# Weights stored chunk by chunk, gathered rows moved to the output products, one-hots made per token

**Profile.** The page is one execution under the profiler, slowest core; times in us unless marked ns, Lnnn a source line. Parts: engine busy times, 40 slices in busy tenths (PEclk is TensorE's granted clock), DMA queues, the critical chain, the costliest instruction groups (busy, mean ns, idle before and its releaser), DMA issues.

```text
span 1748.8 us, 18701 instructions
## 1 busy us (share of the span) xinstructions
PE 1652.9 (95%) x6876; PEld 1157.0 (66%) x6876; DVE 1136.4 (65%) x2464; ACT 222.2 (13%) x486; POOL 621.6 (36%) x536
## 2 busy tenths in 40 slices
PE   8999999989999689999999889999999999999996
PEld 7788878977555475788888666666666666343442
DVE  4442167120378759999965998787685686666663
ACT  2201034101121002211102221110010010000000
POOL 2000000000157823544562333665565446554320
PEclk9999999999999898999999999999999999999998
DMA  9615300874389966998996778999999999999993
GB/s 293 198 53 153 101 7 1 256 244 138 116 308 389 394 241 252 326 371 336 385 390 247 208 214 297 409 408 409 410 410 410 410 399 409 410 409 409 403 342 108
DMA packets 211910, 510.53 MB, mean 292 GB/s; under 512 B 14519, under 2 KB 109752, under 8 KB 210500
## 3 DMA queue, kind: packets, MB, share of 16 engines
q0 software_dynamic: 74672, 271.55, 40.5%
q1 hardware_dynamic: 137148, 237.79, 38.2%
HBM read 497.71 MB, written 16.29 MB: 294 GB/s over the span
## 4 chain that ended last, share of the span: by engine, by line
PE 82%; DMA 11%; DVE 6%; issue 1%; ACT 1%; ACTq 0%
PE ps L713 80%; DMA arena<-in_u_cols_dram 4%; DMA arena<-in_w_in_dram 3%; DMA arena<-in_v_tab_dram 3%; DVE arena L1559 1%; PE ps L725 1%; DMA arena<-in_w_o_dram 1%; DVE arena L1563 1%; DVE arena L1640 1%; DVE hotg L1563 1%; DVE arena L1574 1%; DVE arena L1251 0%; DVE arena L1248 0%; ACT arena L1014 0%; DMA arena<-in_mem_dram 0%
## 5 line engine op out<-in xcount | busy, mean ns | idle before, releaser
L713 PE MATMUL ps<-arena 128*128 128x256 f32 (+6 forms) x5752 | 1464.9, 416 | 62.2 <-issue 16.5
L713 PEld LDWEIGHTS ps<-arena 128*128 128x128 f32 (+2 forms) x5752 | 995.8, 188 | 519.9 <-issue 279.4
L675 POOL DMA_INDIRECT arena<-in_u_tab_dram,experts x256 | 319.2, 1247 | 708.2 <-DVE dots L1574 359.2
L1600 DVE SCALAR_TENSOR_TENSOR arena<-arena,coef 128x1024 f32<-128x1024 f32 x240 | 309.2, 1288 | 108.3 <-DMA arena<-in_v_tab_dram,experts 107.5
L1574 DVE CUSTOM_DVE_ANT_0 arena<-arena 128x1024 f32<-128x1024 f32 x256 | 313.0, 1224 | 99.2 <-DMA arena<-in_u_tab_dram,experts 98.8
L687 POOL DMA_INDIRECT arena<-in_v_tab_dram,experts x256 | 292.0, 1141 | 179.3 <-DVE arena L1600 120.1
L1014 ACT ACTIVATE arena<-ps 128x256 f32<-128x256 f32 (+2 forms) x204 | 85.3, 421 | 677.4 <-PE ps L713 642.6
L1014 ACT ACTIVATE arena<-ps,bT 128x128 f32<-128x128 f32 (+2 forms) x68 | 36.6, 538 | 307.0 <-PE ps L713 306.9
L713 PE MATMUL ps<-hT_low,w_high 128*128 128x512 f32 x160 | 63.1, 394 | 0.6 <-DVE hT_low L1300 0.6
L713 PE MATMUL ps<-hT_high,w_high 128*128 128x512 f32 x160 | 63.0, 394 | 0.0
L713 PE MATMUL ps<-hT_high,w_low 128*128 128x512 f32 x160 | 62.9, 393 | 0.0
(11 more groups left out here) (136 smaller groups left out, 699.7 us busy)
## 6 DMA issues: line engine op xcount, KB each, us to landing
arena<-in_u_cols_dram SPq DMA_DIRECT2D x128, 512.0 KB, 6.8
arena<-in_v_tab_dram SPq DMA_DIRECT2D x128, 512.0 KB, 6.8
arena<-in_w_in_dram SPq DMA_DIRECT2D x37, 1024.0 KB, 6.2
arena<-in_w_o_dram SPq DMA_DIRECT2D x8, 1024.0 KB, 8.1
arena<-in_w_pq_dram SPq DMA_DIRECT2D x8, 1024.0 KB, 5.3
gates_kept<-arena SPq DMA_DIRECT2D x16, 512.0 KB, 4.0
arena<-gates_kept SPq DMA_DIRECT2D x8, 1024.0 KB, 10.1
beta_copies<-beta_rows SPq DMA_DIRECT2D x1, 4608.0 KB
```

The costliest lines, as they stand in the source:

```text
L675: nc.gpsimd.indirect_dma_start(out=u_ring[:, n % ROWS, :], out_offset=None, in_=u_tab[0], in_offset=bass.IndirectOffsetOnAxis(ap=experts[: ...
L713: return nc.tensor.matmul(dst, lhsT, rhs, start=start, stop=stop, skip_group_check=True)
L1600: nc.vector.scalar_tensor_tensor(out=y_acc, in0=row, scalar=by, in1=y_acc, op0=ALU.mult, op1=ALU.add).then_inc(v_used, 1)
```

**Old kernel.**

| what | value |
|---|---|
| median of three runs | 1750.04 us |
| the profiled execution: time, span | 1750.58 us, 1748.8 us |
| TensorE (PE) busy | 1652.9 us, 95% |
| VectorE (DVE) busy | 1136.4 us, 65% |
| HBM traffic | 510.53 MB, mean 292 GB/s |
| DMA packets | 211910, of them 109752 under 2 KB |
| granted TensorE clock, mean | 0.985 |

**Computes.**

```python
z = h @ w_in + b_in                       # 1024 x 6400: Fourier, dilated q/k/v, memory q, 3 branch gates
gates = sigmoid(z[..., COL_C_END:])       # three gates of width 1024
merged = gates[0]*y_a + gates[1]*y_b + gates[2]*y_c     # y_i = branch_i @ w_a, w_b, w_c
h = layer_norm(ALPHA * h + merged @ w_o)
...
# PEER: 8 heads, 128 x 128 experts, 16 chosen for each head and token
q = h @ w_pq
s1, s2 = q1 @ sub_keys1.T, q2 @ sub_keys2.T
v1, i1 = top_k(s1, 16); v2, i2 = top_k(s2, 16)
sc, ic = top_k(v1[:, None] + v2[None, :], 16)
experts = i1[ic // 16] * 128 + i2[ic % 16]
gate = softmax(sc)
act = gelu(einsum('tkd,td->tk', u_tab[experts], h))
y = einsum('tk,tkd->td', gate * act, v_tab[experts])
h = layer_norm(ALPHA * h + y)
```

**Modification.** On the host, seven weight matrices are stored chunk by chunk, so that a chunk is one block with 8 KB (4 KB for `w_a` and `w_c`, 2 KB for `w_b`) of consecutive bytes for each partition. The schedule does 40 pairs in place of 44 by the end of the gate products of tiles 1 to 3, and 50 in place of 48 by the end of the output products; the steps after that keep their sizes, but the last stretch of pairs is two shorter (59 for 61). In the scatter stage only the key one-hot that TensorE loads as weights is still made for eight tokens at once. The gated one-hot is made by one instruction for each token and part, 16 a batch: a row of 128 constants is compared with the token's key and multiplied by its gate part, both read as float32 scalars of the partition.

```diff
--- before.py
+++ after.py
@@ -69,7 +69,7 @@
 TOP_AT = 6
 GATE_UP = 2.0 ** 15
 ACT_LAG = 2
-YO_PAIRS, TAIL_PAIRS = 44, 48
+YO_PAIRS, TAIL_PAIRS = 40, 50
 TOP_PAIRS = 44
 NORM_PAIRS = 6
 REST_PAIRS = 8
@@ -90,7 +90,7 @@
 OUT_CHUNKS = D // CHUNK
 AHEAD_AT = {BATCHES // 8 + k * BATCHES // AHEAD: k for k in range(AHEAD)}
 FIRST_TOPS = 6
-TOP_PAIR = {6: 2, 50: 4, 72: 6, 120: 8, 134: 10, 166: 12, 198: 14}
+TOP_PAIR = {6: 2, 51: 4, 74: 6, 122: 8, 134: 10, 166: 12, 198: 14}
 YO_UNITS = 24
 DOTS_UNTIL = 13
 HELD, EXP_AT = 48, 56
@@ -118,7 +118,7 @@
         if n < DOTS_UNTIL:
             return max(0, LAG * (n - FIRST_TOPS) // (DOTS_UNTIL - FIRST_TOPS))
         return min(YO_PAIRS, LAG + (YO_PAIRS - LAG) * (n - DOTS_UNTIL) // (YO_UNITS - 2 - DOTS_UNTIL))
-    return min(TAIL_PAIRS, YO_PAIRS + (n + 1 - YO_UNITS) // 2)
+    return min(TAIL_PAIRS, YO_PAIRS + (n + 1 - YO_UNITS))
 
 
 def chunk_pairs(c):
@@ -379,9 +379,10 @@
         y_acc = hT[:, :, 0:P]
         ahead = hT[:, :, P:2 * P].rearrange("p (e r) t -> p e r t", e=AHEAD)
         onehots = arena[:, 8 * K:16 * K].bitcast(F16)
-        hots = onehots.rearrange("p (b g x e t) -> p b g x e t", b=2, g=BT // BI, x=2, t=BI)
+        hots = onehots[:, 0:2 * BT * KEYS].rearrange("p (b g e t) -> p b g e t", b=2, g=BT // BI, t=BI)
+        iota_c = onehots[:, 2 * BT * KEYS:2 * BT * KEYS + KEYS]
         hotg_1 = sb("hotg_1", [P, 2 * KEYS * BT], F16)
-        hotg = [t.rearrange("p (g i e t) -> p g i e t", g=BT // BI, i=2, t=BI)
+        hotg = [t.rearrange("p (t i e) -> p t i e", t=BT, i=2)
                 for t in (vt_ring[:, TAB_RING - 1, :].bitcast(F16), hotg_1[:])]
         kept = at(170, 8).rearrange("p (j e t) -> p j e t", j=2, t=KEPT)
         gates_back = [t.rearrange("p (q e t) -> p q e t", e=GRP, t=KEPT) for t in (at(8, 8), at(170, 8))]
@@ -447,9 +448,9 @@
         gate, gate_sum = sb("gate", [P, STEPS, TOPK]), sb("gate_sum", [P, STEPS])
         gate_inv = sb("gate_inv", [P, STEPS])
         dots, act, coef = sb("dots", [P, 2, TOPK]), sb("act", [P, 2, TOPK]), sb("coef", [P, 2, TOPK])
-        keyT = sb("keyT", [P, GW // BI, 2, BI], F16)
-        gateT = at(168, 2).bitcast(F16)[:, 0:2 * GW].rearrange("p (g i t) -> p g i t", i=2, t=BI)
-        scaled = early[:, 256:512].rearrange("p (i t) -> p i t", i=2)
+        keyT, high_16 = sb("keyT", [P, GW], F16), sb("high_16", [P, GW], F16)
+        gate_of = [at(168, 1), early[:, 256:512]]
+        key_of = early[:, 512:768]
         diag = at(169, 1).rearrange("p (j n) -> p j n", j=2)
         ps = ctx.enter_context(nc.psum_tensor("ps", [P, BANKS, 512], F32))
         summed_ps = ps[:, 0:2, :].rearrange("p a (b c) -> p (a b) c", c=P)
@@ -544,10 +545,8 @@
                 if before is not None:
                     wait_full(sp, before)
                 dst = slot01[:, slot] if slot < 2 else slot23[:, slot - 2]
-                cols = slice(n * CHUNK, (n + 1) * CHUNK)
-                w = {"kv": w_mem_kv, "in": w_in, "a": w_a, "b": w_b, "c": w_c, "o": w_o, "pq": w_pq}[what][0]
-                sp.dma_start(dst[:, 0:w.shape[0] // P, :], w.rearrange("(k p) n -> p k n", p=P)[:, :, cols]
-                             ).then_inc(ring_in[slot], 16)
+                w = {"kv": w_mem_kv, "in": w_in, "a": w_a, "b": w_b, "c": w_c, "o": w_o, "pq": w_pq}[what]
+                sp.dma_start(dst[:, 0:w.shape[2], :], w[n]).then_inc(ring_in[slot], 16)
 
             load(0)
             load(1)
@@ -932,7 +931,7 @@
                 for t in range(BT):
                     into = ps[:, units.bank[key] + t // BI, t % BI:BI * KEYS:BI]
                     for i in range(2):
-                        last = mm(into, hots[:, b % 2, t // BI, 1, :, t % BI], hotg[b % 2][:, t // BI, i, :, t % BI],
+                        last = mm(into, hots[:, b % 2, t // BI, :, t % BI], hotg[b % 2][:, t, i, :],
                                   i == 0, i == 1)
                 last.then_inc(full, 1)
 
@@ -1429,14 +1428,14 @@
                     column_stats(h_tile(tile), r, n, OUT_CHUNKS)
                 elif what == "ET":
                     r = key[1]
-                    fours = slice(r * P // BI, (r + 1) * P // BI)
-                    by_four = lambda t: t.rearrange("p (g t) -> p g t", t=BI)
-                    for x in range(2):
-                        nc.vector.tensor_copy(keyT[:, fours, x, :], by_four(bank(key, x * P, (x + 1) * P)))
-                    c.link(nc.vector.tensor_scalar(scaled[:, r, :], bank(key, 2 * P, 3 * P), GATE_UP, None, ALU.mult))
-                    c.link(nc.vector.tensor_copy(gateT[:, fours, 0, :], by_four(scaled[:, r, :])))
-                    nc.vector.tensor_tensor(gateT[:, fours, 1, :], by_four(scaled[:, r, :]), gateT[:, fours, 0, :],
-                                            ALU.subtract).then_inc(done, 1)
+                    mine = slice(r * P, (r + 1) * P)
+                    high, low = gate_of[0][:, mine], gate_of[1][:, mine]
+                    nc.vector.tensor_copy(keyT[:, mine], bank(key, P, 2 * P))
+                    nc.vector.tensor_copy(key_of[:, mine], bank(key, 0, P))
+                    c.link(nc.vector.tensor_scalar(low, bank(key, 2 * P, 3 * P), GATE_UP, None, ALU.mult))
+                    c.link(nc.vector.tensor_copy(high_16[:, mine], low))
+                    c.link(nc.vector.tensor_copy(high, high_16[:, mine]))
+                    nc.vector.tensor_tensor(low, low, high, ALU.subtract).then_inc(done, 1)
 
             def first_norm(g):
                 c.wait()
@@ -1553,16 +1552,16 @@
                 elif b == 0:
                     wait_done(dve, ("ET", GT - 1))
                     dve.wait_ge(h_out, 16)
-                fours = slice(b * BT // BI, (b + 1) * BT // BI)
-                n = BT // BI * 2
-                wide = lambda t: t[:, fours].rearrange("p g x t -> p (g x) t").unsqueeze(2).broadcast_to([P, n, KEYS, BI])
-                c.link(nc.vector.tensor_tensor(
-                    hots[:, b % 2].rearrange("p g x e t -> p (g x) e t"),
-                    iota_x[:].unsqueeze(1).broadcast_to([P, n, KEYS, BI]), wide(keyT), ALU.is_equal))
-                for g in range(BT // BI):
-                    last = nc.vector.tensor_tensor(
-                        hotg[b % 2][:, g], hots[:, b % 2, g, 0].unsqueeze(1).broadcast_to([P, 2, KEYS, BI]),
-                        gateT[:, b * BT // BI + g].unsqueeze(2).broadcast_to([P, 2, KEYS, BI]), ALU.mult)
+                    c.link(nc.vector.tensor_copy(iota_c, iota_x[:, :, 0]))
+                mine = keyT[:, b * BT:(b + 1) * BT].rearrange("p (g t) -> p g t", t=BI)
+                nc.vector.tensor_tensor(
+                    hots[:, b % 2], iota_x[:].unsqueeze(1).broadcast_to([P, BT // BI, KEYS, BI]),
+                    mine.unsqueeze(2).broadcast_to([P, BT // BI, KEYS, BI]), ALU.is_equal)
+                for t in range(BT):
+                    token = slice(b * BT + t, b * BT + t + 1)
+                    for i in range(2):
+                        last = nc.vector.tensor_scalar(hotg[b % 2][:, t, i, :], iota_c, key_of[:, token],
+                                                       gate_of[i][:, token], ALU.is_equal, ALU.mult)
                 last.then_inc(hot_ready, 1)
 
             def dot(s, k):
@@ -1759,6 +1758,12 @@
         "ln1_g", "ln1_b", "w_pq", "sub_keys1", "sub_keys2", "u_tab", "v_tab", "ln2_g", "ln2_b"]
 
 
+def by_chunk(w):
+
+    rows, cols = w.shape[1:]
+    return np.ascontiguousarray(w[0].reshape(rows // P, P, cols // CHUNK, CHUNK).transpose(2, 1, 0, 3))
+
+
 def kernel(**inputs):
     import numpy as _np
     import concourse.bacc as _bacc
@@ -1769,7 +1774,8 @@
     arrays, args = {}, {}
     given = {name: _np.ascontiguousarray(inputs[name]) for name in _INS}
     u_cols = _np.ascontiguousarray(given["u_tab"].reshape(KEYS, KEYS, DK, P).transpose(0, 3, 2, 1))
-    for name, a in {**given, **shape_constants(), "u_cols": u_cols}.items():
+    chunked = {name: by_chunk(given[name]) for name in ("w_in", "w_a", "w_b", "w_c", "w_mem_kv", "w_o", "w_pq")}
+    for name, a in {**given, **chunked, **shape_constants(), "u_cols": u_cols}.items():
         arrays[f"in_{name}_dram"] = a
         args[name] = nc.dram_tensor(f"in_{name}_dram", a.shape, _mybir.dt.from_np(a.dtype), kind="ExternalInput").ap()
     args["out"] = nc.dram_tensor("out_0_dram", (1, SEQ, D), F32, kind="ExternalOutput").ap()
```

**Forecast.** TensorE, busy for 1652.9 of 1748.8 us, was taken to bound nearly the whole kernel, with VectorE pacing the scatter stage. The sum was 1750 - 12 - 3 - 2 - 1 + 3 = 1735 us, range 1721 to 1749 us.

**Effect.** The edit cost 2.2% of the run time.

The changed kernel takes 1788.78 us, median of four runs (1785.12 to 1790.65), against 1749.7 us for the kernel before, now also the median of four. The ratio is 1.0216, with a 95% interval of 1.0191 to 1.0241: slower by about 39 us. The prediction said 1735 us.

What follows compares the result with a forecast made beforehand.

Steps and rivals of the forecast that it cites:

- loss of 3 us in the scatter stage: Scatter stage: a batch's small instructions take 2.55 against 2.45 us, adding 3 us over 32 batches.
- the sixteen small instructions start about 0.12 us apart if they behave like the pair of small ones: Scatter stage, VectorE: the new gated one-hot instructions of a batch take 1.9 us together.
- the early gain: Before the scatter stage, mainly from gate to output products: 12 us idle time, 3 us clock, 2 us input-weight waits.
- its way to the slower side: Scatter stage: two float32 scalars make instructions cost 0.19 us, adding 40 us, about 1772 us; chance of slower 0.10.
- That VectorE paces the scatter stage: Scatter stage: VectorE, busy for 115.19 of 129 us, sets the pace; TensorE's own part stays under it.
- 12 of idle time: Change from gate to output products, 560 to 620 us: TensorE's 16.4 us idle hole mostly closes, saving 12 us.
- 3 of clock: Change from gate to output products: 3 us gained from TensorE's lowered clock, which costs about 5 us there.
- 2 near 380 us: Near 380 us: shorter waits for input weights give 2 us.
- 1 us in the dense sums: Dense sums, where rows and tables fill the DMA engines: two pairs fewer give 1 us.
- The saving in DMA time for the layout: Weight loads: larger pieces save about 0.6 us per 1 MB chunk, 7 us for a dozen in the crowded stretch.

**Why the prediction was wrong.**

The forecast was 1735 us, from a gain of about 18 us early on and a loss of 3 us in the scatter stage. The kernel took 1788.78 us. The main cause is that each of the 512 new VectorE instructions, 16 for each of 32 batches of tokens, reads two float32 scalars from memory. It holds the engine for 0.2225 us, and 0.103 us with two constants in its place. In the scatter stage VectorE sets the pace, so that this lengthened the stage from 126.9 to 173.5 us. With the one-hots alone put back to the old form the kernel took 1741.84 us (ratio 0.9937); with the new form kept and its two scalars replaced by constants it took 1735.93 us. What the engine does with such a scalar in the 0.06 us that each costs, no run shows.

**The step that failed: "the sixteen small instructions start about 0.12 us apart if they behave like the pair of small ones".** The two instructions the price was read from, 128x32 `tensor_scalar`s of the top-k code at 765 us, carry constants. They were a fair price for that form: in a run that made the sixteen in four forms, those with two constants started every 0.103 us. They say nothing of a scalar that is read per partition. Sixteen at 0.2225 us are 3.56 us, where I had 1.9 us; 1.66 us times 32 batches is 53 us of VectorE work. That this equals the 53.8 us between 1735 and 1788.78 us is chance. The stage grew by 46.6 us where I had 3 us, 43.6 us too little; the other 10 us are the early gain and the dense sums, by the traces 11 us gained and 3 us lost where I had 18 us gained. The prediction named the scalars as its way to the slower side, at 0.19 us and 1772 us, and gave that way at most one chance in ten; none of its rows gave the 0.19 us, and none spoke against it.

The Trainium skill, "VectorE: DVE Perf Modes", section on the TRN2 errata, prices a VectorE instruction between buffers in SBUF at 58 cycles plus the columns divided by the mode's factor, at 0.96 GHz. As an estimate by that page, 128 float16 columns in the fourfold mode are (58 + 32) / 0.96 = 94 ns. The form with constants agrees nearly (103 ns). The form of the change does not: 222 ns, and it is the measurement that decides.

**That VectorE paces the scatter stage** was right. With 8 small instructions a batch in place of 16, and TensorE's products unchanged in number, the stage took 123.7 us and the kernel 1741.96 us. TensorE's lower clock in the stage did not set the time: in the same 129 us in which its granted clock averaged 0.91, between its levels of 1.2 and 2.4 GHz, TensorE was busy for only 85.31 us and VectorE for 128.27 us. With the one-hots put back the clock was 1.00 from 925 to 1060 us.

Behind the stage, from the start of the dense sums to the end, the changed kernel took 3 us more than the kernel before. The length of the stage does not explain them. These are the first 36 us of the dense sums, with the length, the busy time and count of TensorE, its weight loads, VectorE, ScalarE and GpSimd, then TensorE's granted clock, the DMA share and GB/s: in the kernel before, in the changed one, in the one with the one-hots put back, and in the one with eight small instructions a batch.

```profile
1068.84:1104.84 36.00, 36.00 (x123) 23.45 (x124) 33.04 (x92) 4.79 (x10) 18.42 (x16) 1.00 0.99 371
1104.34:1140.34 36.00, 36.00 (x116) 22.54 (x117) 32.54 (x88) 4.79 (x10) 17.31 (x15) 0.95 0.94 346
1061.14:1097.14 36.00, 36.00 (x123) 23.45 (x124) 32.55 (x88) 4.79 (x10) 17.70 (x15) 1.00 0.98 360
1058.12:1094.12 36.00, 36.00 (x116) 22.54 (x117) 31.41 (x87) 4.79 (x10) 16.70 (x14) 0.95 0.95 347
```

The last of these kernels had a short stage (123.7 us, at a clock of 1.00), and yet the clock dropped behind it and the part from there to the end took 683.3 us, as in the changed kernel (683.0 us). A clock of 0.95 over 36 us is about 1.8 us, an estimate from these rows, so it is the larger part of the 3 us. With constants in all sixteen it was 0.92 behind a stage of 120.8 us. Each is one trace; why the clock drops behind the new form and not behind the old one stays open.

**The early gain** was forecast as 17 us (12 of idle time, 3 of clock, 2 near 380 us) and 1 us in the dense sums. Layout and pairs together measured 9 us (1741.84 against 1751.19 us; 6 to 16 us by the interval of the ratio). The size was off by about half, and the mechanism was mostly wrong. The idle time of TensorE before the output products was put down to output weights queued behind gathered rows. They were slow, 20.65 us for 1 MB, but they had landed 2.6 us into the 13.3 us of idle time. The rest of it went to VectorE's last gate product, which stands in program order behind pairs whose rows were still in flight: in the trace before, the output products start 0.1 us after that instruction ends. With the weight layout alone the output weights took about 8 us, and the hole stayed (19.2 us, 1750.55 us in all). With the pairs moved alone the total did not change either (1751.13 us): VectorE then waited 9.1 us for TensorE's own gate product, which was late for want of input weights. So two things delayed that last step of VectorE, the pairs ahead of it and the weights behind TensorE's products, and only changing both moved the start, from 605.35 to 596.93 us. Between 560 and 620 us TensorE's idle time fell from 16.4 us to 6.35 us in the trace of the whole change and to 12.2 us in that of the kernel with the old one-hots, though both run the same program there: the 12 us forecast for this hole cannot be checked to better than that.

**The saving in DMA time for the layout** was of the right kind. From 320 to 360 us, where only weights are loaded, the same 284 and 285 GB/s took a share of 0.89 before and 0.81 after: 319 and 352 GB/s at a full share, against the 397 that I had assumed. That is 0.3 us saved for each chunk of 1 MB, not 0.6. But the time of the engines is not the time until a chunk is there. In the crowded stretch from 500 to 620 us, the median from issue to landing of a chunk of input weights fell from 15.4 us to 8.0 us with the layout alone, and that of a gathered row of `v_tab` rose from 7.7 to 10.1 us. So the layout gave the weights their data earlier and VectorE's pairs theirs later, which fits that it gained nothing by itself; no run isolates it. The 2 us near 380 us did not come: the wait for input weights there went from 5.3 to 4.9 us. Over the whole kernel TensorE's waits for input weights fell from 10.6 to 5.4 us.

**What to carry to other kernels.**

Price a short VectorE instruction from one with the same kinds of operands. Where a scalar is read per partition, count each such read as a cost of its own; in this kernel each was 60 ns on an instruction of 103 ns. Sixteen instructions over 128 columns with two such scalars took 3.56 us where the larger ones they replaced took 1.86 us; with constants the sixteen took 1.63 us. When an engine idles before a stage, look for every condition of its start, the work in program order on the other engine among them, and for what each of these waits for in turn. If two causes delay the same step, removing one can show nothing.

**What the runs showed of the hardware that was not expected.**

- `tensor_scalar` on 128 float16 columns, from start to start: 0.103 us with two constants, 0.163 us with one float32 scalar from memory, 0.2225 us with two. On 64 columns with two scalars: 0.206 us. So with two scalars a column costs a quarter of a nanosecond, and about 190 of the 222 ns do not depend on the columns.
- The Trainium skill, "Vector Engine (DVE) Microarchitecture Reference", section on stream behaviour measured on trn2, gives about 75 ns fixed for an instruction in a queue, and 1.0417 ns for a column at one element a cycle. An estimate from it, with a quarter of that for the fourfold mode, 75 + 128 x 0.26 = 108 ns, agrees with the form with constants (103 ns).
- TensorE's 16 scatter products took 1.91 us with the moving gate rows contiguous and 2.06 us with elements four apart, both at a granted clock of 1.00.
- Weights in packets of 8 KB instead of 1 KB moved about 10% more for each unit of DMA time (352 against 319 GB/s at a full share). Between 500 and 620 us, among gathered rows, a chunk of input weights in such packets landed in 8.0 us instead of 15.4 us, while the gathered rows of `v_tab` took 10.1 us instead of 7.7 us. The layout made no difference to the time of the kernel by itself (ratio 0.9997).
